# The weighted sum of expert rows in four column strips instead of two, with ScalarE turning the rotation back

## The chip, the cores and the metric

The kernel runs on one core of a Trainium2 chip. The metric is the device time of one execution in microseconds (us). Everything is float32.

## The reference, cut to what matters

The program is one layer of a decoder trunk over 1024 prompt tokens and 64 sample tokens, width 1024. A mixer (projections, a gated recurrence, a short convolution, attention into 256 memory tokens, an output projection) is followed by a layer norm that gives `x1`. Then comes PEER, a retrieval of single-neuron experts:

```
e = ...                                   # 16 experts of 16384 for each token and each of 8 heads
g = softmax(top_s)                        # their gates
act = gelu(einsum('td,thkd->thk', x1, u_tab[e]))
f   = einsum('thk,thkd->td', g * act, v_tab[e])
y   = layernorm(alpha * x1 + f)
```

Each token reads 128 rows `u` and 128 rows `v` of 1024 floats. The change touches only the last two lines: the sum over `v` rows and the final layer norm.

## The kernel before, in words

The 1088 tokens form nine tiles: eight of 128 and a last one of 64. The work on experts runs in 1088 *slots*; a tile of 128 tokens has 128 slots. One slot handles one head for 8 tokens: 8 tokens times 16 experts are 128 expert rows on 128 partitions.

For slot n, in order:

- GpSimd (line 671) issues one indirect DMA of 128 rows of 8 KB (`u` and `v` of an expert side by side), 1 MB in all, into `ring[n % 8]`. It first waits until slot n-8 is used (semaphore `used`), so that the ring holds eight gathers.
- VectorE (line 1525) multiplies the `u` half with the replicated tokens `xrep` and sums: 128 dot products (`dots`).
- ScalarE (lines 1126, 1130, 1135) makes gelu, times the gate, and spreads it with a mask to a 128x32 weight `wset` (`sets`).
- TensorE (`combine`, line 940) multiplies that weight by the `v` half and accumulates in PSUM. The 32 output rows are a quarter (a *strip* of 32 partitions) of the tile's sum, which lives in banks 0 and 1 (128 x 1024). The 1024 columns go as two products of 512; the second one writes the strip two places further on, so the right half of the sum is rotated by 64 partitions. In the trace a float32 product is two MATMUL instructions, so a slot has four. The last product of the slot raises `used`.

Each engine walks the slots in its own program order. The mixer of the later tokens is spread over slots 0 to about 600 by a plan written out by hand (`PLAN`, one step per slot): after its slot work each engine does the plan's steps for that slot (`mix`). SyncE works through a plan of its own (weights, `x1` loads, `y` stores).

At the end of a tile (slot number `TILE_END`, 128 k), VectorE's `finish` (line 1476) runs in pieces behind the dot products of the following slots. Its first piece comes behind the dot product of slot `TILE_END`+2: alpha times `x1` plus the sum, out of PSUM into `yout` (line 1480), then `res_done`. TensorE's first `combine` of the next tile waits for `res_done`, as it overwrites the same banks. The other pieces take bn_stats, three small copies that undo the rotation of the statistics (1487 to 1489), the aggregate, ScalarE's square root (line 1112), a reciprocal, two small copies for the rotated half (1496, 1497), and four scale-and-add instructions over 512 columns (1502, 1508). SyncE loads `x1` rotated and stores `y` turned back, in three DMAs each (two for the last tile's store).

`replicate` (line 924) spreads 8 tokens of `x1` over 128 partitions with two products, and ScalarE copies them to `xrep` (line 1108), once per group of up to eight slots.

Of the kernel before, what the change touches and what calls it, by code (L numbers as in the profile page):

```python
# [27 lines left out]
HALF = D // 2  # L28
WIN = 3
# [328 lines left out]
def build(nc, A, O):  # L358
# [64 lines left out]
    bsr = sb("bsr", [P, 12])  # L423
    mv = sb("mv", [P, 4])
    mvr = sb("mvr", [P, 4])
# [27 lines left out]
    kbank, xr, ybank = bank[3], ps[:, 6 * 512:8 * 512], ps[:, 0:D]  # L453
# [11 lines left out]
    sq_mm, prep_done, uexp_done, dve_c = sem("sq_mm"), sem("prep_done"), sem("uexp_done"), sem("dve_chain")  # L465
    k_mm, r_in, r_exp, e_ready, g_ready, sel_mm, idx_ready, gT_ready = (
# [36 lines left out]
    def quad(t, c):  # L503

        return (c if t < TILES else c % 2), ((c + 2) % 4 if t < TILES else c % 2 + 2)
# [22 lines left out]
    def _(sp):  # L528
        HP = P // 2

# [23 lines left out]
        def load_x1(t):  # L554

            r0 = t * P
            sp.wait_ge(st_x1[t % 3], 16 * (t // 3 + 1))
            sp.dma_start(x1b[t % 2][:, 0:HALF], O["x1"][r0:r0 + P, 0:HALF]).then_inc(ld_x1b[t % 2], 16)
            sp.dma_start(x1b[t % 2][0:HP, HALF:], O["x1"][r0 + HP:r0 + P, HALF:]).then_inc(ld_x1b[t % 2], 16)
            sp.dma_start(x1b[t % 2][HP:P, HALF:], O["x1"][r0:r0 + HP, HALF:]).then_inc(ld_x1b[t % 2], 16)  # L560

        def store_y(t):

            r0 = t * P
            if t < TILES:
                sp.dma_start(O["y"][r0:r0 + P, 0:HALF], yout[:, 0:HALF]).then_inc(st_y, 16)
                sp.dma_start(O["y"][r0 + HP:r0 + P, HALF:], yout[0:HP, HALF:]).then_inc(st_y, 16)
            else:
                sp.dma_start(O["y"][r0:r0 + HP, 0:HALF], yout[0:HP, 0:HALF]).then_inc(st_y, 16)
            sp.dma_start(O["y"][r0:r0 + HP, HALF:], yout[HP:P, HALF:]).then_inc(st_y, 16)  # L570

# [83 lines left out]
        sp.wait_ge(st_y, 48 * TILES + 32)  # L655
# [21 lines left out]
    def _(pe):  # L677
# [236 lines left out]
        def replicate(g):  # L914

            t, c_, m_, _ = GROUPS_OF[g]
            if g >= 1:
                pe.wait_ge(xr_cp, g)
            if g == 0:
                pe.wait_ge(ld["sel"], 16)  # L920
            pe.wait_ge(ld_x1b[t % 2], 48 * (t // 2 + 1))
            for hf in range(2):
                lo = 32 * ((c_ + 2 * hf) % 4)
                last = mm(xr[:, hf * HALF:(hf + 1) * HALF], sel_s[lo:lo + 32, m_, :],  # L924
                          x1b[t % 2][lo:lo + 32, hf * HALF:(hf + 1) * HALF], start=True, stop=True)
# [38 lines left out]
    def _(act):  # L964
# [144 lines left out]

        def dev2(t):  # L1110
# [10 lines left out]
        for n in range(NSLOT):  # L1121
# [16 lines left out]
            if u:  # L1138
# [7 lines left out]
            mix(n)  # L1146
        dev2(TILES)
# [3 lines left out]
    def _(dve):  # L1151
# [6 lines left out]
        did(V.memset(eps[:, 1:2], LN_EPS))  # L1158
        chain.wait()
        dve.wait_ge(ld["par"], 16)  # L1160
# [312 lines left out]

        HP = P // 2

        def finish(t):

            dve.wait_ge(used, TILE_END[t])
            dve.wait_ge(st_y, 48 * t)
            did(V.scalar_tensor_tensor(yout, x1b[t % 2], ALPHA, ybank, ALU.mult, ALU.add))  # L1480
# [6 lines left out]
            did(V.tensor_copy(bsr[:, 0:6], bst[:, 0:6]))  # L1487
            did(V.tensor_copy(bsr[0:HP, 6:12], bst[HP:P, 6:12]))
            did(V.tensor_copy(bsr[HP:P, 6:12], bst[0:HP, 6:12]))
            chain.wait()  # L1490
            link(V.bn_aggr(mv[:, 0:2], bsr[:, :]))
# [8 lines left out]
            for hf, s_ in ((0, mv), (1, mvr)):  # L1500
                z = yout[:, hf * HALF:(hf + 1) * HALF]
                did(V.scalar_tensor_tensor(z, z, s_[:, 0:1], ln_v[:, 2, hf * HALF:(hf + 1) * HALF], ALU.subtract,
                                           ALU.mult))
            yield
            chain.wait()
            for hf, s_ in ((0, mv), (1, mvr)):
                z = yout[:, hf * HALF:(hf + 1) * HALF]
                did(V.scalar_tensor_tensor(z, z, s_[:, 3:4], ln_v[:, 3, hf * HALF:(hf + 1) * HALF], ALU.mult,
                                           ALU.add))
# [8 lines left out]
        for n in range(NSLOT):  # L1518
# [9 lines left out]
            if t >= 1 and n - TILE_END[t - 1] == 2:  # L1528
# [103 lines left out]
```

## Time and profile before

| | us |
|---|---|
| median of 3 runs | 3273.26 |
| lowest, highest | 3269.31, 3274.66 |
| the profiled execution | 3269.15 |
| its span | 3267.3 |

| engine | busy us | share of the span |
|---|---|---|
| TensorE matmul (PE) | 2525.7 | 77% |
| VectorE (DVE) | 2146.8 | 66% |
| ScalarE (ACT) | 1432.7 | 44% |
| GpSimd (POOL) | 1235.9 | 38% |

The span is the time from the first to the last instruction of the profiled execution. Busy shares are averages over stages. The page also has, for 40 equal slices of the span, the busy tenths of each engine and of the 16 DMA engines, and the clock that TensorE was granted (9 tenths or more mean full clock). "Idle before" is the time that an engine stood still before an instruction, with what ended it.

### The profile page before, as it was taken

The page shows a single profiled execution, that of the slowest core. Times are in us where ns is not written, and L with a number is a line of the kernel's source. Part 1 is how long each engine was busy: PE and PEld are TensorE (multiplying, and loading weights), DVE is VectorE, ACT ScalarE, POOL GpSimd, SP SyncE. Part 2 cuts the span into 40 slices and gives each one's busy share as a digit, 9 for nine tenths or more (in the row PEclk, how much of TensorE's full clock was granted, in tenths as well). Part 3 has the DMA queues.
Part 4 walks back from the last instruction along what each step waited for, and adds up shares of the span by engine and source line. Part 5 has one row for each costly group of instructions (what it writes and reads, how often), then busy time and mean ns, then how long its engine had stood idle before and what let it go on. Part 6 is the DMA issues. An engine that isn't in the chain of part 4 may idle for free.

```text
span 3267.3 us, 36242 instructions
## 1 busy us (share of the span) xinstructions
PE 2525.7 (77%) x10228; PEld 741.7 (23%) x10228; DVE 2146.8 (66%) x4901; ACT 1432.7 (44%) x4042; POOL 1235.9 (38%) x1092
## 2 busy tenths in 40 slices
PE   8889988789787898677887878876676766666675
PEld 4443432222111232122331112321111111110010
DVE  3545767878766567777767666556666666764554
ACT  3415545566434434456544334434444343443343
POOL 0014433344444344444334444343434343443342
PEclk9989998889898899799887988997767677777677
DMA  3449999899999999999989999999999999999997
GB/s 140 164 187 402 420 417 410 321 365 412 420 420 421 416 420 420 407 399 378 405 335 411 420 420 420 417 416 421 421 411 416 418 412 420 411 419 421 411 413 321
DMA packets 199720, 1265.55 MB, mean 387 GB/s; under 512 B 24160, under 2 KB 27488, under 8 KB 59616
## 3 DMA queue, kind: packets, MB, share of 16 engines
q0 software_dynamic: 156672, 1140.92, 85.1%
q1 hardware_dynamic: 42848, 122.32, 9.9%
q8 instruction: 82, 1.34, 0.2%
q14 instruction: 118, 0.97, 0.1%
HBM read 1245.49 MB, written 17.66 MB: 387 GB/s over the span
## 4 chain that ended last, share of the span: by engine, by line
issue 55%; POOL 33%; DMA 6%; PE 2%; DVE 2%; ACT 1%; POOLq 0%; SPq 0%; DVEq 0%; ACTq 0%
POOL arena L671 33%; DMA arena<-in_uv,idxT 5%; DVE arena L1525 1%; PE ps L940 1%; PE ps L698 1%; POOLq L663 0%; PE ps L720 0%; PE ps L924 0%; DMA arena<-in_w_in 0%; PE ps L889 0%; DVE bst L1485 0%; ACT wt L1130 0%; ACT wset L1135 0%; DVE bst L1383 0%; DVE arena L1393 0%
## 5 line engine op out<-in xcount | busy, mean ns | idle before, releaser
L671 POOL DMA_INDIRECT arena<-in_uv,idxT x1088 | 1235.7, 1136 | 2001.1 <-PE ps L940 1727.6
L940 PE MATMUL ps<-arena,wset 128*32 128x512 f32 x4352 | 1403.9, 746 | 659.4 <-ACT wset L1135 601.2
L1525 DVE CUSTOM_DVE_ANT_0 arena<-arena 128x1024 f32<-128x1024 f32 x1088 | 1329.9, 1224 | 838.8 <-DMA arena<-in_uv,idxT 798.6
L1126 ACT ACTIVATE gel<-acts 128x1 f32<-128x1 f32 x1088 | 219.8, 202 | 1403.8 <-DVE acts L1525 1402.1
L940 PEld LDWEIGHTS ps<-arena,wset 128*32 128x32 f32 x4352 | 176.9, 119 | 1600.2 <-ACT wset L1135 1394.1
L1130 ACT ACTIVATE wt<-gel,gT 128x1 f32<-128x1 f32 x1088 | 320.5, 295 | 102.5 <-ACT gel L1126 2.6
L1135 ACT ACTIVATE wset<-arena,wt 128x32 f32<-128x32 f32 x1088 | 349.5, 321 | 36.0
L698 PE MATMUL ps<-arena 128*128 128x384 f32 (+1 forms) x768 | 311.0, 524 | 28.7 <-DMA arena<-in_w_in 15.2
L859 PE MATMUL ps<-arena 128*128 128x128 f32 (+3 forms) x1024 | 294.8, 420 | 9.4 <-DMA arena<-in_wq 7.8
L924 PE MATMUL ps<-arena 32*128 32x512 f32 x704 | 243.8, 774 | 0.2 <-ACT arena L1108 0.2
L859 PEld LDWEIGHTS ps<-arena 128*128 128x128 f32 x1024 | 164.8, 194 | 208.4 <-issue 171.8
L698 PEld LDWEIGHTS ps<-arena 128*128 128x128 f32 x768 | 137.0, 201 | 249.8 <-issue 209.0
L1108 ACT ACTIVATE arena<-ps 128x1024 f32<-128x1024 f32 x176 | 177.3, 1007 | 21.9 <-PE ps L924 21.8
L1126 ACT ACT_TABLE_LOAD x81 | 103.9, 1283 | 5.9 <-DVE acts L1525 4.5
L924 PEld LDWEIGHTS ps<-arena 32*128 32x128 f32 x704 | 62.6, 217 | 154.6 <-issue 152.3
L838 PE MATMUL ps<-arena 128*128 128x512 f32 x160 | 91.7, 656 | 0.0
L1525 DVE DVE_READ_ACCUMULATOR2_ANT acts<- 128x1 f32 x1088 | 89.7, 82 | 0.0
L909 PE MATMUL ps<-consts,eg 128*32 128x16 f32 x2176 | 42.0, 194 | 14.7 <-issue 14.6
L1407 DVE MAX8 val<-ps 128x8 f32<-128x128 f32 x136 | 40.0, 294 | 20.2 <-PE ps L889 20.0
L817 PE MATMUL ps<-arena 128*128 128x512 f32 x96 | 43.1, 610 | 6.1 <-DVEq L1187 6.1
L909 PEld LDWEIGHTS ps<-consts,eg 128*32 128x32 f32 x2176 | 35.6, 120 | 41.3 <-issue 41.0
L1096 ACT ACT_TABLE_LOAD x34 | 43.6, 1283 | 0.6
(171 smaller groups left out, 1514.1 us busy)
## 6 DMA issues: line engine op xcount, KB each, us to landing
arena<-in_wq SPq DMA_DIRECT2D x64, 512.0 KB
arena<-in_w_in SPq DMA_DIRECT2D x48, 512.0 KB
arena<-in_uv,idxT POOLq DMA_INDIRECT x1088
arena<-in_w_outs SPq DMA_DIRECT2D x16, 512.0 KB
arena<-scratch_q SPq DMA_DIRECT2D x30, 256.0 KB
arena<-in_x_tok SPq DMA_DIRECT2D x9, 512.0 KB, 8.1
scratch_x<-arena SPq DMA_DIRECT2D x9, 512.0 KB
arena<-in_w_out SPq DMA_DIRECT2D x1, 4096.0 KB, 13.6
```

The lines of the kernel that those rows point to most:

```text
L671: pool.indirect_dma_start(out=ring[n % RING], out_offset=None, in_=A["uv"], in_offset=bass.IndirectOffsetOnAxis(ap=idxT[t % 2][:, col:col ...
L698: last = mm(out_, w_[:, kk, :], x_[:, kk, :], start=kk == 0, stop=kk == KD - 1)
L838: last = mm(bank[MB[ti]], y_, w_[:, k2, :], start=k == 0, stop=k == KD - 1)
L859: last = mm(o_[:, 0:hi - lo], w_[:, k, :], x8(zone2, b)[:, k, lo:hi], start=k == 0, stop=k == KD - 1)
L909: last = mm(kbank[32 * jj:32 * jj + 32, o:o + 16].rearrange("p (c m) -> p c m", c=4), eg[:, e0 + 16 - 16 * e:e0 + 48 - 16 * e], pick[:, 2 ...
L924: last = mm(xr[:, hf * HALF:(hf + 1) * HALF], sel_s[lo:lo + 32, m_, :], x1b[t % 2][lo:lo + 32, hf * HALF:(hf + 1) * HALF], start=True, sto ...
L940: last = mm(ps[r0:r0 + 32, hf * HALF:(hf + 1) * HALF], wset[n % SETS][:, :], v[:, hf * HALF:(hf + 1) * HALF], start=first, stop=final)
L1108: A_(xrep[g % 2], xr, ACT.Copy).then_inc(xr_cp, 1)
L1126: A_(gel[:, n % COLS:n % COLS + 1], acts[:, n % COLS:n % COLS + 1], ACT.Gelu).then_inc(gelus, 1)
L1130: A_(wt[:, n % COLS:n % COLS + 1], gel[:, n % COLS:n % COLS + 1], ACT.Copy, scale=gT[t % 2][:, col:col + 1]).then_inc(weights, 1)
L1135: A_(wset[n % SETS][:, :], masks[:, m_, :], ACT.Copy, scale=wt[:, n % COLS:n % COLS + 1]).then_inc(sets, 1)
L1525: V.tensor_tensor_reduce(out=ring[n % RING][:, 0:D], in0=ring[n % RING][:, 0:D], in1=xrep[g % 2], scale=1.0, scalar=0.0, op0=ALU.mult, op1 ...
```

## The change

- `combine` makes four products of 256 columns, each in another strip (c, c+1, c+2, c+3 modulo 4), instead of two of 512 in two strips. A slot has eight MATMUL instructions instead of four. The sum's column quarter q is thus rotated by 32 q partitions.
- The accumulation is opened and closed otherwise: ahead of a tile's first slot, two products of a zero 128x128 weight with 512 columns start banks 0 and 1; behind its last slot two more such products stop them, and the last of these raises `used`. All others run with `start=False, stop=False`.
- New `take_y` on ScalarE, behind its work for slot `TILE_END`+1 (and once at the end): 11 copies of 256 columns move the sum from PSUM to `yout`, turning each quarter back. It waits for `used` of the tile's last slot, and raises `y_cp`, for which TensorE's first slot of the next tile waits now.
- `finish` starts one slot later (`TILE_END`+3), waits for `y_cp` and adds from `yout` instead of PSUM. The small copies for the rotation are gone, and the four instructions over 512 columns are two over 1024.
- `x1` and `y` lie unturned: one DMA for each load and each store. `replicate` takes both halves from the same 32 partitions.

```diff
         def load_x1(t):
-            r0 = t * P
             sp.wait_ge(st_x1[t % 3], 16 * (t // 3 + 1))
-            sp.dma_start(x1b[t % 2][:, 0:HALF], O["x1"][r0:r0 + P, 0:HALF]).then_inc(ld_x1b[t % 2], 16)
-            sp.dma_start(x1b[t % 2][0:HP, HALF:], O["x1"][r0 + HP:r0 + P, HALF:]).then_inc(ld_x1b[t % 2], 16)
-            sp.dma_start(x1b[t % 2][HP:P, HALF:], O["x1"][r0:r0 + HP, HALF:]).then_inc(ld_x1b[t % 2], 16)
+            load(ld_x1b[t % 2], x1b[t % 2], O["x1"][t * P:(t + 1) * P, :])
...
         def combine(n):
             t, c_, m_, h, g, i = SLOT[n]
             pe.wait_ge(sets, n + 1)
-            quads = 4 if t < TILES else 2
-            first = m_ == 0 and h == 0 and c_ < quads
-            final = m_ == 3 and h == (7 if t < TILES else 3) and c_ >= 4 - quads
-            if n and SLOT[n - 1][0] != t:
-                pe.wait_ge(res_done, t)
             v = ring[n % RING][:, D:2 * D]
-            for hf in range(2):
-                r0 = 32 * quad(t, c_)[hf]
-                last = mm(ps[r0:r0 + 32, hf * HALF:(hf + 1) * HALF], wset[n % SETS][:, :],
-                          v[:, hf * HALF:(hf + 1) * HALF], start=first, stop=final)
+            if n == 0 or SLOT[n - 1][0] != t:
+                if t:
+                    pe.wait_ge(y_cp, t)
+                for hf in range(2):
+                    mm(bank[hf], zero[:, :], ln[:, 0:HALF], start=True, stop=False)
+            for q in range(4):
+                r0 = 32 * ((quad(t, c_) + q) % 4)
+                last = mm(ps[r0:r0 + 32, q * QRT:(q + 1) * QRT], wset[n % SETS][:, :], v[:, q * QRT:(q + 1) * QRT],
+                          start=False, stop=False)
+            if n == TILE_END[t] - 1:
+                for hf in range(2):
+                    last = mm(bank[hf], zero[:, :], ln[:, 0:HALF], start=False, stop=True)
             last.then_inc(used, 1)
...
+        def take_y(t):
+            act.wait_ge(used, TILE_END[t])
+            act.wait_ge(yo_ready, t)
+            act.wait_ge(st_y, 16 * t)
+            A_(yout[:, 0:QRT], ps[:, 0:QRT], ACT.Copy)
+            for q, w_ in ((1, 32), (2, 64), (3, 32)):
+                for r0 in range(0, P, w_):
+                    lo = (r0 + 32 * q) % P
+                    last = A_(yout[r0:r0 + w_, q * QRT:(q + 1) * QRT], ps[lo:lo + w_, q * QRT:(q + 1) * QRT], ACT.Copy)
+            last.then_inc(y_cp, 1)
...
+            if t >= 1 and n - TILE_END[t - 1] == 1:
+                take_y(t - 1)
...
         def finish(t):
-            dve.wait_ge(used, TILE_END[t])
-            dve.wait_ge(st_y, 48 * t)
-            did(V.scalar_tensor_tensor(yout, x1b[t % 2], ALPHA, ybank, ALU.mult, ALU.add))
+            dve.wait_ge(y_cp, t + 1)
+            did(V.scalar_tensor_tensor(yout, x1b[t % 2], ALPHA, yout, ALU.mult, ALU.add))
...
-            if t >= 1 and n - TILE_END[t - 1] == 2:
+            if t >= 1 and n - TILE_END[t - 1] == 3:
                 closing = finish(t - 1)
```

## Rows read from the trace of the kernel before

**Rows 1.** The page: busy times, DMA engines in 40 slices (tenths), queues.
```profile
PE 2525.7 (77%) x10228; PEld 741.7 (23%) x10228; DVE 2146.8 (66%) x4901; ACT 1432.7 (44%) x4042; POOL 1235.9 (38%) x1092
...
DMA  3449999899999999999989999999999999999997
...
q0 software_dynamic: 156672, 1140.92, 85.1%
q1 hardware_dynamic: 42848, 122.32, 9.9%
```
**Rows 2.** Waits: waiting group, what it waited for, us, times, longest.
```profile
POOL arena L671 <- PE ps L940: 1727.6, 972, 17.9
...
PE ps L940 <- DVEq L1482: 38.4, 8, 7.1
```
**Rows 3.** Stretches of 50 us: busy times, PE clock, DMA share, GB/s.
```profile
600.00:650.00 50.00, 40.05 (x186) 13.45 (x182) 35.86 (x79) 29.83 (x66) 14.66 (x14) 0.84 0.83 289
650.00:700.00 50.00, 38.21 (x179) 12.09 (x180) 43.10 (x100) 31.36 (x70) 18.55 (x15) 0.86 0.87 334
...
1650.00:1700.00 50.00, 38.98 (x146) 18.41 (x145) 29.37 (x85) 14.05 (x40) 13.44 (x13) 0.76 0.83 313
...
2500.00:2550.00 50.00, 32.13 (x104) 5.09 (x100) 30.61 (x75) 19.18 (x64) 18.91 (x20) 0.80 1.01 420
```
**Rows 4.** Timeline of TensorE, two slots at either clock: start, us.
```profile
2498.98 1.92 PE L940 MATMUL ps<-arena,wset 128*32 128x512 f32 x4 [0.55 <-ACT wset L1135]
...
2506.48 1.05 PE L940 MATMUL ps<-arena,wset 128*32 128x512 f32 x4 [1.06 <-ACT wset L1135]
```
**Rows 5.** Waits of TensorE from 560 to 700 us, columns as rows 2.
```profile
PE ps L940 <- ACT wset L1135: 27.1, 15, 3.9
```
**Rows 6.** Timeline around the end of the eighth tile (slot 1024).
```profile
3094.76 1.92 PE L940 MATMUL ps<-arena,wset 128*32 128x512 f32 x4
...
3097.99 0.32 ACT L1135 ACTIVATE wset<-arena,wt 128x32 f32<-128x32 f32 x1
...
3099.73 1.22 DVE L1480 SCALAR_TENSOR_TENSOR arena<-arena,ps 128x1024 f32<-128x1024 f32 x1
...
3101.15 4.15 PE L940 MATMUL ps<-arena,wset 128*32 128x512 f32 x12 [4.46 <-DVEq L1482]
...
3103.34 0.94 POOL L671 DMA_INDIRECT arena<-in_uv,idxT  x1 [5.20 <-PE ps L940]
```
**Rows 7.** Short stretches at the tile ends 128, 256 and 1024, as rows 3.
```profile
636.00:640.00 4.00, 4.00 (x8) 1.25 (x7) 2.96 (x11) 0.00 (x0) 1.01 (x1) 0.57 0.66 229
994.00:998.00 4.00, 3.74 (x6) 0.72 (x6) 2.64 (x6) 0.90 (x4) 0.94 (x1) 0.51 1.03 424
...
3102.00:3106.00 4.00, 4.00 (x16) 1.04 (x12) 2.87 (x7) 1.64 (x6) 1.92 (x3) 0.75 0.40 115
```
**Rows 8.** Timeline: full-array products, eight in a row, and one after a pause.
```profile
23.05 7.03 PE L720 MATMUL ps<-arena 128*128 128x512 f32 x16
...
994.26 1.92 PE L940 MATMUL ps<-arena,wset 128*32 128x512 f32 x4 [5.66 <-DVEq L1482]
996.11 2.03 PE L838 MATMUL ps<-arena 128*128 128x512 f32 x2
```
**Rows 9.** Timeline: two ScalarE copies out of PSUM, back to back.
```profile
44.94 0.66 ACT L1007 ACTIVATE arena<-ps 128x256 f32<-128x256 f32 x2 [2.31 <-PE ps L727]
```
**Rows 10.** Groups by line: busy us, mean ns of one, idle before.
```profile
L1007 ACT ACTIVATE arena<-ps 128x256 f32<-128x256 f32 x2 | 0.7, 380 | 2.3 <-PE ps L727 2.3
```
**Rows 11.** Timeline of the end.
```profile
3254.54 1.92 PE L940 MATMUL ps<-arena,wset 128*32 128x512 f32 x4 [1.41 <-ACT wset L1135]
3256.51 1.22 DVE L1480 SCALAR_TENSOR_TENSOR arena<-arena,ps 128x1024 f32<-128x1024 f32 x1 [3.00 <-PE ps L940]
3257.87 1.29 DVE L1485 BATCH_NORM_STATS2 bst<-arena 128x6 f32<-128x512 f32 x2
...
3263.13 0.75 DVE L1508 SCALAR_TENSOR_TENSOR arena<-arena,mvr 128x512 f32<-128x512 f32 x1
3263.96 0.47 SPq L569 DMA_DIRECT2D out_y<-arena  x1
```

More of the change, by code:

```diff
@@ L28 @@
 HALF = D // 2
+QRT = D // 4
 WIN = 3
@@ L422, in build @@
     bst = sb("bst", [P, 12])
-    bsr = sb("bsr", [P, 12])
     mv = sb("mv", [P, 4])
-    mvr = sb("mvr", [P, 4])
+    zero = sb("zero", [P, P])
     bst1 = sb("bst1", [P, 12])
@@ L452, in build @@
     MB = [2, 4, 5]
-    kbank, xr, ybank = bank[3], ps[:, 6 * 512:8 * 512], ps[:, 0:D]
+    kbank, xr = bank[3], ps[:, 6 * 512:8 * 512]
     ld = {k: sem("ld_" + k) for k in ("consts", "par", "cvst", "scst", "wrg", "memT", "wkv", "ln", "wout", "keys",
@@ L465, in build @@
     sq_mm, prep_done, uexp_done, dve_c = sem("sq_mm"), sem("prep_done"), sem("uexp_done"), sem("dve_chain")
+    pe_zero, y_cp = sem("pe_zero"), sem("y_cp")
     k_mm, r_in, r_exp, e_ready, g_ready, sel_mm, idx_ready, gT_ready = (
@@ L503, in quad @@
     def quad(t, c):
-        return (c if t < TILES else c % 2), ((c + 2) % 4 if t < TILES else c % 2 + 2)
+        return c if t < TILES else c % 2
     def per(u):
@@ L528, in _ @@
     def _(sp):
-        HP = P // 2
         def load(name, dst, src):
@@ L554, in load_x1 @@
         def load_x1(t):
-            r0 = t * P
             sp.wait_ge(st_x1[t % 3], 16 * (t // 3 + 1))
-            sp.dma_start(x1b[t % 2][:, 0:HALF], O["x1"][r0:r0 + P, 0:HALF]).then_inc(ld_x1b[t % 2], 16)
-            sp.dma_start(x1b[t % 2][0:HP, HALF:], O["x1"][r0 + HP:r0 + P, HALF:]).then_inc(ld_x1b[t % 2], 16)
-            sp.dma_start(x1b[t % 2][HP:P, HALF:], O["x1"][r0:r0 + HP, HALF:]).then_inc(ld_x1b[t % 2], 16)
+            load(ld_x1b[t % 2], x1b[t % 2], O["x1"][t * P:(t + 1) * P, :])
         def store_y(t):
[L564 to L570, printed above, removed]
+            rows = min(P, NT - t * P)
+            sp.dma_start(O["y"][t * P:t * P + rows, :], yout[0:rows, :]).then_inc(st_y, 16)
         def load_q(u):
@@ L654, in _ @@
         sp.wait_ge(st_state, 16)
-        sp.wait_ge(st_y, 48 * TILES + 32)
+        sp.wait_ge(st_y, 16 * (TILES + 1))
     @block.gpsimd
@@ L920, in replicate @@
                 pe.wait_ge(ld["sel"], 16)
-            pe.wait_ge(ld_x1b[t % 2], 48 * (t // 2 + 1))
+            pe.wait_ge(ld_x1b[t % 2], 16 * (t // 2 + 1))
             for hf in range(2):
-                lo = 32 * ((c_ + 2 * hf) % 4)
+                lo = 32 * c_
                 last = mm(xr[:, hf * HALF:(hf + 1) * HALF], sel_s[lo:lo + 32, m_, :],
@@ L947, in _ @@
             mix(v)
+        pe.wait_ge(pe_zero, 1)
+        pe.wait_ge(ld["ln"], 16)
         u = 0
@@ L1146, in _ @@
             mix(n)
+        take_y(TILES)
         dev2(TILES)
@@ L1158, in _ @@
         did(V.memset(eps[:, 1:2], LN_EPS))
+        did(V.memset(zero[:, :], 0.0))
         chain.wait()
+        dve.nop().then_inc(pe_zero, 1)
         dve.wait_ge(ld["par"], 16)
@@ L1472, in copy_idx @@
             V.tensor_copy(idxT[t % 2][:, k * 32:k * 32 + 32], kbank[:, 0:32]).then_inc(idx_ready, 1)
-        HP = P // 2
         def finish(t):
-            dve.wait_ge(used, TILE_END[t])
-            dve.wait_ge(st_y, 48 * t)
-            did(V.scalar_tensor_tensor(yout, x1b[t % 2], ALPHA, ybank, ALU.mult, ALU.add))
+            dve.wait_ge(y_cp, t + 1)
+            did(V.scalar_tensor_tensor(yout, x1b[t % 2], ALPHA, yout, ALU.mult, ALU.add))
             chain.wait()
@@ L1486, in finish @@
             chain.wait()
[L1487 to L1491, printed above, removed]
+            link(V.bn_aggr(mv[:, 0:2], bst[:, :]))
             dve.nop().then_inc(v2_done, 1)
@@ L1495, in finish @@
             link(V.reciprocal(mv[:, 3:4], mv[:, 2:3]))
-            did(V.tensor_copy(mvr[0:HP, :], mv[HP:P, :]))
-            did(V.tensor_copy(mvr[HP:P, :], mv[0:HP, :]))
-            chain.wait()
+            link(V.scalar_tensor_tensor(yout, yout, mv[:, 0:1], ln_v[:, 2, :], ALU.subtract, ALU.mult))
             yield
[L1500 to L1509, printed above, removed]
+            did(V.scalar_tensor_tensor(yout, yout, mv[:, 3:4], ln_v[:, 3, :], ALU.mult, ALU.add))
             chain.wait()
```

## Prediction, made before the changed kernel ran

> **What bounds the kernel now.** I read the page's busy line first: TensorE leads with 77%, which tempts one to call it the bound [rows 1]. The line of DMA slices beside it says otherwise: from the fourth slice on nearly every one is at nine tenths or more, and the two queues together fill 95% of the span [rows 1]. The stretches confirm it: late in the kernel 420 GB/s at a share of 1.01 while TensorE, VectorE and ScalarE all have room [rows 3]. So the gathers set the pace: one of 1 MB every 2.5 us (1.0486 MB at 420 GB/s). GpSimd waits for TensorE to free a ring slot 1727.6 us in all, which costs nothing as long as the DMA queue still has issued gathers [rows 2]. What is worth anything is therefore only time in which the DMA engines are short of gathers. I find three such places after the start:
>
> - the mixer stretches: from 600 to 700 us (shares 0.83 and 0.87 against 1.01, so 9 + 7 = 16 us lost), and again from 1650 to 1700 us (0.83, 9 us) [rows 3]; most of the second is GpSimd's longest wait, 17.9 us [rows 2], behind a load of attention values that the change does not touch;
> - the tile ends: TensorE waits for `res_done` 38.4 us over eight times [rows 2]. At slot 1024 the DMA share falls to 0.40 for 4 us; at slot 128 to 0.66; at two more to about 0.9; at the four others it stays at 1.01 or above, as at slot 256 [rows 7];
> - the tail, 13 us from the last slot's product to the end [rows 11].
>
> **The change part by part.**
>
> *Four strips.* A slot's products take 1.05 us at 2.4 GHz and 1.92 us at 1.2 GHz [rows 4]. Two passes of 512 columns follow one another in each strip, and the two strips run beside each other; the rest, about 0.18 us, is the drain. Taken away the drain, half of the columns per strip leave 0.87/2 + 0.18 = 0.62 us, and 1.06 us at the lower clock, if four strips run beside each other as two do. The trace before has no four wide strips, so the bounds are 0.62 and, if only two run at a time, 1.05. I take 0.62. That is 0.43 to 0.86 us off each slot. In the DMA-bound stretches it only lets a ring slot go 0.4 to 0.9 us earlier and buys nothing. Where the mixer makes the gathers short, TensorE is 76 to 80% busy at a clock of 0.84 to 0.86 [rows 3], and between 560 and 700 us (40 slots) it waited for ScalarE's weight in only 15 [rows 5]: in the other 25 it was itself late. With 0.5 us for each of these, two thirds of it on the path, I take 8 us of the 16 back, and 2 us in the second stretch: -10 us. The bounds are 0 (VectorE, 43 of 50 us busy, bounds it too) and -18 (all of the first).
>
> *The pause at a tile end.* Worked out at slot 1024 [rows 6]. Before: the last product ends at 3096.7, VectorE's addition at 3100.95, TensorE restarts at 3101.15, the first new slot is used at 3103.1 and GpSimd issues at 3103.34. After, step by step:
>
> 1. The old tile's last slot starts at 3094.76 and takes 1.06, its two stopping zero products follow. A full-array product of 512 columns takes 7.03/8 = 0.88 us at 2.4 GHz; one at 1.2 GHz, behind the pause at slot 256, took 2.03 with its drain [rows 8], so two take 1.75 or 3.5 us. Here the clock is low: `used` comes at about 3099.3.
> 2. ScalarE has ended slot 1025's weight at 3098.31 and waits until 3099.4. Its copies: two of 128x256 out of PSUM take 0.66 together and one alone 0.38, so the second adds 0.28 [rows 9, 10]. Eleven take 0.38 + 10 x 0.28 = 3.2 us. No row has 32 partitions; if time went with partitions the eleven would be no more than four full copies, 1.2 us, and if nothing overlapped they would be 4.2. I take 3.2, as the nearest row is one of the same columns. `y_cp` at 3102.7.
> 3. TensorE then makes two starting zero products. After such a pause it runs at the lower clock: the granted clock is 0.51 in the stretch behind slot 256 [rows 7], and the first slot took 1.92 there too [rows 8]. So 3.4 us, then the slot's 0.9: used at 3107.0 instead of 3103.1, 3.9 us later.
>
> Where the last slot runs at the higher clock (five of the eight ends), step 1 hides behind ScalarE's weight, and the delay is 3.3 + 3.4 + 1.0 after that weight against 2.8 + 1.9, thus 3.0 us. Over eight ends about 26 us. At the four hungry ends all of it is lost, 14; at the four others I take half of 12, since each keeps some queue; the earlier release of ring slots gives back 0.5 at each. 14 + 6 - 4 = 16 us. Bounds: 5 (zero products at the higher clock, 1.7 less each, and all cover used) and 26.
>
> Queued behind the new waits: on ScalarE the gelu of slot `TILE_END`+2 and those after it, 3 to 4 us late, caught up at 1.0 us of work per 2.5 us slot while TensorE stands anyway; on VectorE the dot product of slot `TILE_END`+4, behind an addition that waits at most some 0.5 us for `y_cp`; on SyncE the `x1` load, some 2.5 us later behind `res_done`, and the weights behind it, which are issued two uses ahead and have 8 steps of cover.
>
> The Trainium skill, "TensorEngine Tiling (Array Packing)", section Performance Considerations, warns that column tiling speeds up TensorE and leaves the emptying of PSUM, which can become the bottleneck, and advises to share it between ScalarE and VectorE. Here that is the pause: 3.2 us on one engine against VectorE's single 1.22. By that advice, with VectorE taking half of the copies, y_cp would come about 1.6 us earlier and the sum be some 8 us less.
>
> *The start.* Two zero products ahead of slot 0, a memset and the wait for `ln`: TensorE waits there for the weights of slot 0 anyway, and SyncE loads `sel`, for which it already waits, behind `ln`. I take 0; without that cover it would be 2 us.
>
> *DMAs of x1 and y.* Three become one with rows of 4 KB. The hardware queue takes 323 us of all engines for 122.32 MB, 2.64 us per MB, the gathers 2780/1140.9 = 2.44 [rows 1]. About 9 MB could gain 0 to 2 us: -1.
>
> *The tail* [rows 11]. From 3254.54: slot 1.0 and stopping products 3.5 (low clock) give 3259.0; copies 3.2 and a handover, 3262.3; addition 1.3, statistics 1.3, aggregate 0.25, square root 0.3 and its handovers, reciprocal 0.2; then two instructions of 1.28 instead of four of 0.75. VectorE ends at about 3268.4 instead of 3263.9, +4.5; one DMA issue instead of two gives back 0.5. +4 us; 2 with the higher clock.
>
> **Sum.** 16 + 4 - 10 - 1 = +9 us on the profiled execution's 3269.15 gives 3278. The median of the runs shown is 4.1 above that execution, so 3282 us.
>
> **The rivals.**
>
> - *The mixer decides, faster.* If TensorE is the whole cause of the hungry mixer stretches, and the zero products run at full clock as the gathers' queues cover most pauses: -18 + 5 + 2 - 1 = -12, 3261 us. For it: TensorE is the busiest engine there [rows 3]. Against: VectorE is as busy from 650 to 700 us, and the clock behind each pause was low. It decides from 15 us regained on.
> - *Only two strips run at a time.* Then the slot stays at 1.05, nothing comes from the mixer, and the ends lose their 4 us of relief: 16 + 4 + 4 - 1 = +23, 3296 us. For it: two strips are all that the trace shows. Against: they do run beside each other fully.
> - *Covered.* The four ends that are not hungry pay nothing, and the mixer gives as much as the ends and the tail take: 10 + 4 - 13 - 1 = 0, 3273 us.
> - *The clock.* TensorE with less to do is granted the lower clock more often. The late stretch shows 0.80, with 32 of 50 us busy [rows 3]. The Trainium skill, "TensorE: Matmul & The Clock Gate", section "The HAM clock gate", says that the low clock is the default and that activity lifts it; by that rule the mixer's products could slow. In rows: if from 600 to 700 us the clock fell from 0.85 to 0.75, 78 us of TensorE work would grow by some 10 and take back what the strips give: 16 + 4 - 1 = +19 in all, 3292 us.
>
> **How the numbers follow.** Main case (3275 to 3289) 0.45; covered 0.2; faster 0.17; two strips 0.08; clock 0.1. About 0.2% (6.5 us) is what a measurement of this kernel can tell from no change. Faster than that: 0.20; within: 0.27; slower: 0.53. The range for 8 in 10 is 3260 to 3298.
>
> **What would show it.** Right: eight MATMULs of a slot in about 0.62 us; VectorE's wait for `y_cp` small; TensorE's idle before the first zero product at a tile end 5 to 6 us, and GpSimd's gap at slot 1032 near 9 us instead of 5.2; DMA shares of the 50 us stretches with tile ends lower; from 600 to 700 us higher than before; the last product to the end 17 us instead of 13. Wrong: slots at 1.05; zero products that cost 1.7 us a pair at the tile ends; eleven copies in under 2 us; the mixer stretches at a share of 1.0, or lower than before.

## The result, and the profile of the changed kernel

| kernel | us, median of 5 | lowest, highest | ratio to before, 95% |
|---|---|---|---|
| before | 3270.92 | 3269.31, 3274.66 | |
| after | 3288.48 | 3282.43, 3292.06 | 1.0048 [1.0034, 1.0063] |

The change costs 17.6 us where 9 were forecast. Timed once more it cost less, 1.0036 [1.0024, 1.0048] (the run `r9_after_again` below), so 12 to 18 us is what there is to explain.

The page of the kernel after: the span, busy times, granted clock and DMA slices, the hardware queue, and four groups of instructions (busy us, mean ns, idle before), the last of them from the view of groups by line.

```profile
span 3289.2 us, 45093 instructions
PE 2433.6 (74%) x14652; PEld 921.3 (28%) x14652; DVE 2136.3 (65%) x4839; ACT 1473.8 (45%) x4141; POOL 1238.4 (38%) x1092
PEclk9988987788798799688777878885555555555555
DMA  3449999799999999999999999999999999999997
q1 hardware_dynamic: 40048, 122.31, 9.7%
L931 PE MATMUL ps<-arena,wset 128*32 128x256 f32 x8704 | 936.1, 521 | 734.4 <-ACT wset L1143 721.5
L915 PE MATMUL ps<-arena 32*128 32x512 f32 x704 | 499.1, 843 | 1.0 <-ACT arena L1104 1.0
L928 PE MATMUL ps<-arena,zero 128*128 128x512 f32 x36 | 31.6, 1028 | 44.1 <-ACT arena L1115 38.5
L1115 ACT ACTIVATE arena<-ps 32x256 f32<-32x256 f32 (+1 forms) x90 | 33.9, 377 | 1.1
```

TensorE is busy for only 92 us less than in [rows 1], though the slots' products take 936.1 us where they took 1403.9 before. One group, whose length the prediction never prices, takes 255 us more. It is `replicate`, the two products that spread tokens of `x1` over all partitions. The same group in the page of the kernel before:

```profile
L924 PE MATMUL ps<-arena 32*128 32x512 f32 x704 | 243.8, 774 | 0.2 <-ACT arena L1108 0.2
```

A slot's eight products at the higher clock, timeline of the kernel after:

```profile
247.47 0.64 PE L931 MATMUL ps<-arena,wset 128*32 128x256 f32 x8
```

The stretches of 50 us of the kernel after (busy times, clock, DMA share, GB/s), to be held against [rows 3]:

```profile
600.00:650.00 50.00, 42.59 (x216) 16.53 (x212) 37.93 (x86) 26.73 (x62) 14.26 (x12) 0.66 0.76 286
650.00:700.00 50.00, 34.24 (x165) 11.95 (x164) 35.53 (x93) 30.52 (x70) 17.03 (x14) 0.82 0.84 320
1650.00:1700.00 50.00, 44.10 (x228) 24.77 (x224) 25.77 (x72) 18.11 (x51) 15.34 (x13) 0.71 0.89 343
2500.00:2550.00 50.00, 30.49 (x240) 9.98 (x240) 27.69 (x61) 17.52 (x60) 21.31 (x21) 0.53 1.01 421
```

The reader is to see that from 600 to 700 us the DMA share is 0.76 and 0.84 where it was 0.83 and 0.87. The stretch that the strips were to feed got hungrier; in the profile of `r9_after_again`, the same kernel, the two shares are 0.72 and 0.91. At 1650 us the share rose, from 0.83 to 0.89. Late in the kernel the clock fell from 0.80 to 0.53 and the DMA engines are as full as before.

The end of the tile at slot 1024, timeline (start, us, engine and line, idle before):

```profile
3107.24 1.08 PE L931 MATMUL ps<-arena,wset 128*32 128x256 f32 x8
3108.25 3.78 PE L935 MATMUL ps<-arena,zero 128*128 128x512 f32 x4
...
3109.59 0.32 ACT L1143 ACTIVATE wset<-arena,wt 128x32 f32<-128x32 f32 x1
3112.07 0.39 ACT L1111 ACTIVATE arena<-ps 128x256 f32<-128x256 f32 x1 [2.15 <-PE ps L935]
...
3112.46 3.87 ACT L1115 ACTIVATE arena<-ps 32x256 f32<-32x256 f32 x10
3116.48 3.50 PE L928 MATMUL ps<-arena,zero 128*128 128x512 f32 x4 [4.45 <-ACT arena L1115]
3119.91 1.50 PE L931 MATMUL ps<-arena,wset 128*32 128x256 f32 x24
3120.85 1.99 POOL L662 DMA_INDIRECT arena<-in_uv,idxT  x1 [7.61 <-PE ps L931]
```

From the end of ScalarE's weight for slot 1025 to GpSimd's issue behind the first new slot: 3120.85 - 3109.91 = 10.94 us, before 3103.34 - 3098.31 = 5.03 [rows 6]. That is 5.9 more; 3.9 were forecast. GpSimd's own gap there is 7.61 us, before 5.20; near 9 was forecast.

### The profile page after: what moved, and what is told of

Its sections match the earlier page's. It is cut to its first block, busy times and chain, and to the rows that moved or that the text cites. A ratio compares the mean times of both kernels' runs of the same rounds, so it can differ in the third digit from the quotient of the medians.

```text
span 3289.2 us, 45093 instructions
## 1 busy us (share of the span) xinstructions
PE 2433.6 (74%) x14652; PEld 921.3 (28%) x14652; DVE 2136.3 (65%) x4839; ACT 1473.8 (45%) x4141; POOL 1238.4 (38%) x1092
## 3 DMA queue, kind: packets, MB, share of 16 engines
q1 hardware_dynamic: 40048, 122.31, 9.7%
## 4 chain that ended last, share of the span: by engine, by line
issue 58%; POOL 33%; DMA 4%; PE 3%; DVE 1%; ACT 1%; POOLq 0%; SPq 0%; DVEq 0%; ACTq 0%
POOL arena L662 33%; DMA arena<-in_uv,idxT 3%; PE ps L689 1%; DVE arena L1520 1%; POOLq L654 0%; PE ps L931 0%; PE ps L711 0%; ACT arena L1115 0%; PE ps L915 0%; PE ps L935 0%; DMA arena<-in_w_in 0%; PE ps L928 0%; PE ps L829 0%; DVE arena L1502 0%; DVE bst L1495 0%
## 5 line engine op out<-in xcount | busy, mean ns | idle before, releaser
L931 PE MATMUL ps<-arena,wset 128*32 128x256 f32 x8704 | 936.1, 521 | 734.4 <-ACT wset L1143 721.5
L931 PEld LDWEIGHTS ps<-arena,wset 128*32 128x32 f32 x8704 | 210.7, 128 | 1505.7 <-ACT wset L1143 1233.8
L915 PE MATMUL ps<-arena 32*128 32x512 f32 x704 | 499.1, 843 | 1.0 <-ACT arena L1104 1.0
L689 PE MATMUL ps<-arena 128*128 128x384 f32 (+1 forms) x768 | 347.3, 576 | 27.0 <-DMA arena<-in_w_in 15.8
L915 PEld LDWEIGHTS ps<-arena 32*128 32x128 f32 x704 | 157.8, 247 | 235.7 <-issue 232.0
L689 PEld LDWEIGHTS ps<-arena 128*128 128x128 f32 x768 | 152.3, 222 | 184.7 <-issue 149.0
L850 PEld LDWEIGHTS ps<-arena 128*128 128x128 f32 x1024 | 166.9, 196 | 126.7 <-issue 93.5
L829 PE MATMUL ps<-arena 128*128 128x512 f32 x160 | 97.9, 696 | 0.0
L928 PE MATMUL ps<-arena,zero 128*128 128x512 f32 x36 | 31.6, 1028 | 44.1 <-ACT arena L1115 38.5
L808 PE MATMUL ps<-arena 128*128 128x512 f32 x96 | 44.5, 626 | 6.1 <-DVEq L1200 6.1
L880 PEld LDWEIGHTS ps<-arena 128*128 128x128 f32 x256 | 39.9, 238 | 32.3 <-issue 30.2
```

What stands on the lines that cost most here:

```text
L689: last = mm(out_, w_[:, kk, :], x_[:, kk, :], start=kk == 0, stop=kk == KD - 1)
L808: last = mm(o_, x8(zone2, b)[:, k, ti * P:(ti + 1) * P], w_out[:, k, half * HALF:(half + 1) * HALF], start=k == 0, stop=k == KD - 1)
L829: last = mm(bank[MB[ti]], y_, w_[:, k2, :], start=k == 0, stop=k == KD - 1)
L850: last = mm(o_[:, 0:hi - lo], w_[:, k, :], x8(zone2, b)[:, k, lo:hi], start=k == 0, stop=k == KD - 1)
L931: last = mm(ps[r0:r0 + 32, q * QRT:(q + 1) * QRT], wset[n % SETS][:, :], v[:, q * QRT:(q + 1) * QRT], start=False, stop=False)
```

## The experiments

My theory when I had seen this: four causes act at once. The strips give something back in the mixer stretches; `replicate`, the 11 copies and the zero products each take something. The rival to each is that the piece is hidden behind the gathers, as most of TensorE's time is [rows 1]. All ratios are to the kernel before on the same chip, and the intervals are at 95%.

### Replicate: put alone into before, taken out of after

In `replicate` both products had read different partitions of `x1`, since its right half lay turned; now both read the same 32. One line each way. In both kernels the right half of a group's tokens thus comes from other tokens, so their outputs are not the reference's.

```diff
  # r1_before_rep_one_group, from before
-                lo = 32 * ((c_ + 2 * hf) % 4)
+                lo = 32 * c_
  # r4_after_rep_two_groups, from after
-                lo = 32 * c_
+                lo = 32 * ((c_ + 2 * hf) % 4)
```

> The kernel before with one edit: replicate takes both halves of x1 from the same 32 partitions, as the changed kernel does (so the right half of the replicated tokens is that of other tokens). Theory A: this is the term that the prediction left out. The two products of replicate no longer run beside each other, 176 of them grow from 1.13 to 1.98 us at 2.4 GHz (2.08 to 3.77 at 1.2), TensorE gets some 200 us more work, and the mixer stretches lose 4 to 9 us: 3275 to 3280 us. Rival B: the extra work lies beside gathers everywhere, 3271 us, no change; then the hungry mixer stretches of the changed kernel come from its zero products and pauses alone.

> The changed kernel with replicate's right half read from the partitions two strips further on, so that its two products run in two row groups again (the right half is that of other tokens). Theory A: 5 to 10 us less, 3279 to 3284, and the DMA share from 550 to 700 us back above 0.85. Rival B (beside gathers everywhere): no change, 3288.

Measured: put into before, 1.0083 [1.0066, 1.0100], 27 us slower. Taken out of after, 0.9969 [0.9958, 0.9980]; after itself stands at 1.0042 (mean of its two), so 24 us came off. Both expectations had the direction and a third of the size, 4 to 10 us. The group's rows of `r1_before_rep_one_group` and `r4_after_rep_two_groups`, by line:

```profile
L924 PE MATMUL ps<-arena 32*128 32x512 f32 x704 | 437.2, 749 | 0.2 <-ACT arena L1108 0.2
```
```profile
L915 PE MATMUL ps<-arena 32*128 32x512 f32 x704 | 273.9, 864 | 2.2 <-ACT arena L1104 2.2
```

The mean of one instruction hardly tells them apart, 749 and 864 ns: with two beside each other each is long. The busy sum does. One `replicate` at full clock, timeline of before and of `r1_before_rep_one_group`:

```profile
320.53 1.13 PE L924 MATMUL ps<-arena 32*128 32x512 f32 x4
```
```profile
341.64 1.98 PE L924 MATMUL ps<-arena 32*128 32x512 f32 x4
```

At the lower clock it is 2.08 and 3.78 (nearly all of the 176 take one of the two, in either kernel). Stretches of before, then of `r1_before_rep_one_group`:

```profile
350.00:400.00 50.00, 49.90 (x265) 21.84 (x263) 36.25 (x97) 26.25 (x69) 22.20 (x17) 1.00 1.02 420
400.00:450.00 50.00, 47.04 (x252) 21.32 (x250) 34.31 (x93) 22.51 (x63) 19.76 (x17) 1.00 1.02 418
```
```profile
350.00:400.00 50.00, 49.78 (x240) 22.33 (x240) 30.16 (x80) 21.85 (x57) 17.46 (x15) 1.00 1.00 397
400.00:450.00 50.00, 49.81 (x240) 22.08 (x239) 31.05 (x80) 23.82 (x62) 18.28 (x15) 1.00 0.98 375
```

TensorE had next to nothing free there already in before. By the starts of the slots' dot products this execution loses 14 us between slots 32 and 64 (about 325 to 425 us), another 7 between slots 440 and 495, and from slot 512 to the end only 4 more. So in before, `replicate` is hidden in the long DMA-bound part and not where TensorE is full.

In the changed kernel the price falls elsewhere. The same stretch of after, then a later one of `r4_after_rep_two_groups`:

```profile
400.00:450.00 50.00, 44.59 (x318) 23.03 (x310) 34.50 (x92) 23.11 (x64) 20.24 (x16) 1.00 1.02 419
```
```profile
650.00:700.00 50.00, 33.36 (x179) 12.23 (x182) 44.33 (x103) 31.86 (x71) 19.31 (x16) 0.83 0.95 371
```

With the shorter slots, TensorE has room from 400 to 450 us even with the slow `replicate`, and the DMA engines are full. Up to slot 64 after and `r4_after_rep_two_groups` are within 0.4 us of each other; at slot 256 after is 15.2 us behind it and at slot 512 21.5 (`r9_after_again`: 5.6 and 15.8). So there the time goes in the mixer stretches from about 500 to 850 and from 1350 to 1750 us. The stretches from 550 to 700 us alone do not separate the kernels: their mean share is 0.82 in after, 0.87 in `r9_after_again` and 0.88 in `r4_after_rep_two_groups`.

The Trainium skill, "TensorE: Matmul & The Clock Gate", section "Part 3: Packing small matmuls — row/col tiling", draws small products that run beside each other as tiles in different row groups of the array, 32 rows each. The rows of these runs agree: 1.13 us for two groups and 1.98 for one.

### Zero products

`r2_after_no_zero` leaves out the four zero products of a tile; the sum is the same. The first product into each strip of each bank carries the start flag, the last one the stop flag. Since a strip is entered by its left or right quarter of the bank first, depending on `c_`, the flags follow both:

```diff
-                for hf in range(2):
-                    mm(bank[hf], zero[:, :], ln[:, 0:HALF], start=True, stop=False)
+            begin, end_ = m_ == 0 and h == 0, m_ == 3 and h == (7 if t < TILES else 3)
+            hi = 3 if t < TILES else 2
...
+                first = begin and c_ < hi and (c_ == 0 or q % 2 == 1)
+                final = end_ and c_ > 3 - hi and (c_ == 3 or q % 2 == 0)
-                          start=False, stop=False)
-            if n == TILE_END[t] - 1:
-                for hf in range(2):
-                    last = mm(bank[hf], zero[:, :], ln[:, 0:HALF], start=False, stop=True)
+                          start=first, stop=final)
```

> The changed kernel without the zero products: the first real product into each strip of a bank has start=True, the last one stop=True, which computes the same sum. Theory A: each pair cost 3.5 to 3.8 us at 1.2 GHz, one pair at the start and one in the tail whole, two pairs at each tile end of which half is covered: 3.8 + 3.8 + 8 x 2 = 23 us less at most, I expect 12 to 18 less, 3271 to 3277 us. Rival B: the pauses at the tile ends are covered by the queue of gathers and only start and tail give anything: 7 us less, 3281 us.

Measured: 1.0004 [0.9994, 1.0015], 12 us off after's 1.0042.

The Trainium skill, "PSUM — Partial Sum Buffer", in its section on the matmul accumulator, says that a start flag clears the bank's written bits in the quadrants of 32 partitions that the product touches, and nothing of the data. The flags above are placed by that. No row of a run here shows these bits.

### Copies

`r3_after_two_copies` takes the sum with two copies of full height. The sum stays unturned, so its output is not the reference's.

```diff
-            A_(yout[:, 0:QRT], ps[:, 0:QRT], ACT.Copy)
-            for q, w_ in ((1, 32), (2, 64), (3, 32)):
...
+            for hf in range(2):
+                last = A_(yout[:, hf * HALF:(hf + 1) * HALF], bank[hf], ACT.Copy)
```

> The changed kernel with the 11 copies of take_y replaced by two of 128x512, which leave the sum unturned (its columns' rows are permuted in y). 11 copies took 4.3 us in the trace, two should take 1.1. Theory A: 3.2 us less in the tail and 8 x 1 to 3.2 at the tile ends: 8 to 15 less, 3274 to 3280. Rival B: ends covered, 3 us less, 3285.

Measured: 0.9971 [0.9949, 0.9992], 23 us off after, though with a wide interval (16 to 30), where 8 to 15 were expected. Its timeline at slot 1024:

```profile
3096.77 3.25 PE L935 MATMUL ps<-arena,zero 128*128 128x512 f32 x4
...
3100.06 1.09 ACT L1112 ACTIVATE arena<-ps 128x512 f32<-128x512 f32 x2 [1.63 <-PE ps L935]
3101.29 1.95 PE L928 MATMUL ps<-arena,zero 128*128 128x512 f32 x4 [1.27 <-ACT arena L1112]
```

3.2 us shorter copies also bring a starting pair of 1.95 instead of 3.50 us: TensorE stood still for 1.27 us instead of 4.45, and the granted clock is 1.00 from 3101 to 3103 us where it is 0.57 from 3116 to 3120 in after. Over the whole kernel the starting pairs take 19.4 us instead of 31.6. The copies' price therefore includes part of the zero products' price.

Two kernels, each timed once, ask why 11 copies take 4.26 us and not 3.2. Both leave the sum unturned, and the second takes the copies in another order.

```diff
  # r8_unshifted_copies, from after
-                    lo = (r0 + 32 * q) % P
+                    lo = r0
  # r11_copies_in_pairs, from r8
-            for q, w_ in ((1, 32), (2, 64), (3, 32)):
-                for r0 in range(0, P, w_):
-                    lo = r0
+            for r0, q, w_ in [(r, q, 32) for r in (0, 32, 64, 96) for q in (1, 3)] + [(0, 2, 64), (64, 2, 64)]:
+                for lo in [r0]:
```

> The changed kernel with take_y's 11 copies of the same sizes, but each from the partitions that it writes (the sum stays unturned). The trace of the changed kernel has ten of them in 3.87 us, 0.39 apart, where two copies of 128x256 stood 0.28 apart before. If the shift between partitions costs, they come back to 0.28 and take_y to 3.2 us. Rival: it is the short copies of 32 partitions or the place in PSUM itself, and they stay at 0.39.

> The changed kernel with its 11 copies unshifted and ordered so that two in a row read and write the same 32 partitions (other columns). Theory A: a copy of ScalarE overlaps the one before it only where both are on the same partitions, so the spacing alternates between 0.28 and 0.39 us and the ten take about 3.5 us instead of 3.84. Rival B: short copies never overlap, 3.84 as before.

The full copy and the ten behind it at the end of `r8_unshifted_copies`, then of `r11_copies_in_pairs`:

```profile
3266.77 0.38 ACT L1111 ACTIVATE arena<-ps 128x256 f32<-128x256 f32 x1 [4.88 <-PE ps L935]
3267.05 3.84 ACT L1115 ACTIVATE arena<-ps 32x256 f32<-32x256 f32 x10
```
```profile
3279.09 0.38 ACT L1111 ACTIVATE arena<-ps 128x256 f32<-128x256 f32 x1 [4.88 <-PE ps L935]
3279.37 3.37 ACT L1114 ACTIVATE arena<-ps 32x256 f32<-32x256 f32 x10
```

Reading and writing the same partitions changes next to nothing for the ten (3.84 against 3.87), so the shift isn't the cause. The order is: with neighbours on the same partitions, steps of 0.28 and 0.37 us alternate. In the order of after every copy is on other partitions than the one before, and each step is 0.38 to 0.40. The whole times, 3282.49 and 3294.95, are single ones and say nothing.

### Strips alone, and a version with both

`r5_strips_alone` has the edits of `r2_after_no_zero`, `r3_after_two_copies` and `r4_after_rep_two_groups` together (so neither its sum nor its replicated tokens are the reference's). What is left of the change is the strips, ScalarE's two copies, `finish` in its new place and with fewer instructions, and the single DMAs. No run has the strips with nothing else.

> The changed kernel with all three costs taken away at once: no zero products, two copies of 128x512 instead of 11 (the sum stays unturned), replicate in two row groups (the right half is that of other tokens). What is left of the change is the four strips. Theory A (the strips themselves help where the mixer makes gathers short, as predicted with 10 us): the three savings add up in part, 3235 to 3255 us, well below the kernel before. Rival B (the strips give nothing; the three savings overlap in the same pauses): 3262 to 3272 us.

Measured: 0.9923 [0.9907, 0.9939], 25 us faster than before. It also stands 15 us (9 to 21) under `r4_after_rep_two_groups`, from which it differs by the zero products and the copies alone: this is their joint price once `replicate` is out of the way. Its stretches, behind one of before:

```profile
1500.00:1550.00 50.00, 38.59 (x204) 13.73 (x202) 34.68 (x83) 34.56 (x84) 21.53 (x17) 0.93 0.92 358
```
```profile
650.00:700.00 50.00, 33.88 (x239) 13.39 (x240) 43.06 (x95) 31.03 (x73) 17.72 (x14) 0.83 0.93 352
1500.00:1550.00 50.00, 39.36 (x260) 16.68 (x259) 40.36 (x107) 32.49 (x86) 24.14 (x21) 0.86 1.00 406
2500.00:2550.00 50.00, 27.73 (x218) 7.80 (x218) 39.07 (x100) 21.23 (x65) 20.00 (x20) 0.50 1.01 419
```

From 650 to 700 us the DMA share is 0.93 where it was 0.87 [rows 3], at 1500 it is 1.00 against 0.92. And with a late clock of 0.50 this is the fastest kernel of the study.

`r6_halves_turned` computes the reference with the strips. `x1` and `y` lie turned by halves as before, so that `replicate` reads two groups; the flags are those of `r2_after_no_zero`. ScalarE turns only the odd quarters, and VectorE adds the even ones straight from PSUM. `r10_halves_turned_early` takes the sum one slot earlier. `r7_before_finish_one_earlier` does that alone in before.

```diff
  # r6_halves_turned, from before: take_y, and the head of finish
+            for r0 in range(0, P, 32):
+                lo = (r0 + 32) % P
+                last = A_(y4[r0:r0 + 32, :, 1, :], p4[lo:lo + 32, :, 1, :], ACT.Copy)
+            last.then_inc(y_cp, 1)
...
+            did(V.scalar_tensor_tensor(y4[:, :, 0, :], x4[t % 2][:, :, 0, :], ALPHA, p4[:, :, 0, :], ALU.mult, ALU.add))
+            chain.wait()
+            dve.nop().then_inc(y_a, 1)
+            yield
+            did(V.scalar_tensor_tensor(y4[:, :, 1, :], x4[t % 2][:, :, 1, :], ALPHA, y4[:, :, 1, :], ALU.mult, ALU.add))
  # r10_halves_turned_early, from r6
-            if t >= 1 and n - TILE_END[t - 1] == 1:
+            if t >= 1 and n - TILE_END[t - 1] == 0:
                 take_y(t - 1)
...
-            if t >= 1 and n - TILE_END[t - 1] == 2:
+            if t >= 1 and n - TILE_END[t - 1] == 1:
                 closing = finish(t - 1)
  # r7_before_finish_one_earlier, from before
-            if t >= 1 and n - TILE_END[t - 1] == 2:
+            if t >= 1 and n - TILE_END[t - 1] == 1:
                 closing = finish(t - 1)
```

> The kernel before with four strips, no zero products, x1 and y rotated by halves as before so that replicate keeps its two row groups, and only the second and fourth quarters turned: four ScalarE copies of 32 partitions by 2x256, then VectorE adds the two other quarters straight out of PSUM. It computes the reference. Theory A: it keeps most of what the strips give: 3250 to 3265 us, faster than both kernels. Rival B: four copies of 512 columns and VectorE's 0.7 behind them make the pause as long as before, and the strips give nothing: 3270 to 3275.

> The run with halves rotated and four copies, with take_y behind slot TILE_END's weight instead of TILE_END+1's and VectorE's addition behind the dot product of TILE_END+1: the pause of TensorE at each tile end should be 1 to 2.5 us shorter. Theory A (pauses at tile ends are still paid in part): 2 to 8 us less than that run's 3266, so 3258 to 3264. Rival B (the strips' earlier release of ring slots covers the rest): the same 3266 within 2 us.

> The kernel before with VectorE's addition behind the dot product of slot TILE_END+1 instead of TILE_END+2: the pause of TensorE at a tile end gets up to 2.5 us shorter, nothing else changes. Theory A (pauses at the four hungry ends are paid whole): 4 to 9 us less, 3265 to 3270. Rival B (the queue of gathers covers them): no change, 3274.

> The changed kernel itself on the chip of this call, as the base for the runs that take parts of it away: 1.0034 to 1.0063 times the kernel before, as measured, so 3285 to 3295 us.

| kernel | us, median | ratio to before, 95% |
|---|---|---|
| `r6_halves_turned` | 3266.26 | 0.9979 [0.9970, 0.9988] |
| `r10_halves_turned_early` | 3264.43 | 0.9977 [0.9968, 0.9986] |
| `r7_before_finish_one_earlier` | 3270.98 | 0.9989 [0.9980, 0.9999] |
| `r9_after_again` | 3286.24 | 1.0036 [1.0024, 1.0048] |

TensorE's waits for VectorE's addition at the eight tile ends, in `r6_halves_turned` and in `r10_halves_turned_early` (us, times, longest), against 38.4 us in [rows 2]:

```profile
PE ps L945 <- DVEq L1499: 44.7, 8, 7.8
```
```profile
PE ps L945 <- DVEq L1499: 24.9, 8, 4.6
```

and in `r7_before_finish_one_earlier`:

```profile
PE ps L940 <- DVEq L1482: 16.8, 8, 4.7
```

20 us less waiting did not move the time by anything that the intervals of the two versions can tell. In before, 21.6 us less waiting brought 3.6 us (interval 0.3 to 6.5) where 4 to 9 were expected. So most of the pauses of before is covered by the gathers that are queued, and a small part may be paid. Both versions beat before and after. `r10_halves_turned_early` is 7.5 us faster than before, and that much of the 25 us of `r5_strips_alone` is left once the sum is turned and each tile end carries four copies and two half additions.

## Why the prediction was right or wrong, point by point

The number fell into the forecast range, at about twice the 9 us, by luck: two large errors cancel. The sum was 16 + 4 for the ends and the tail, -10 for the strips and -1 for the DMAs, +9. The runs, taken one after another, show -25 for the strips with what came with them (`r5_strips_alone`), +15 for zero products and copies (`r4_after_rep_two_groups` against it) and +24 for `replicate` (after against `r4_after_rep_two_groups`): +14. The cost of the tile ends and the tail is the part that was foreseen.

Where each kernel stands against before, by the start of a slot's dot product (us, profiled executions; r9 is `r9_after_again`, and so on). Slot 0 itself varies by up to 5, and two executions of one kernel, after and r9, differ by up to 10, so that only large steps within a column mean something:

| slot | after | r9 | r1 | r2 | r4 | r5 | r10 |
|---|---|---|---|---|---|---|---|
| 64 | +5.6 | +4.5 | +20.0 | +6.2 | +5.2 | -2.1 | +2.2 |
| 128 | +12.2 | +4.8 | +22.2 | +12.7 | +3.4 | -2.4 | +1.9 |
| 256 | +16.4 | +6.8 | +20.3 | +13.0 | +1.2 | -8.4 | -3.6 |
| 384 | +15.3 | +6.1 | +20.2 | +12.1 | +0.4 | -9.9 | -3.8 |
| 512 | +11.8 | +6.1 | +27.5 | +6.5 | -9.7 | -23.3 | -13.4 |
| 1024 | +11.6 | +6.2 | +31.0 | +3.3 | -11.7 | -25.5 | -10.4 |
| 1087 | +15.9 | +10.7 | +31.6 | +4.8 | -9.6 | -23.8 | -9.1 |

- **Four strips: the duration right, the worth undersized.** A slot takes 0.64 us at full clock and 1.08 at the lower one; 0.62 and 1.06 were forecast. The rival with only two strips at a time fell. The mis-sized term is the -10 us for the mixer stretches, with 18 as the most: with everything else taken off, the change brings 25 us. Of its two parts, the 8 us for the first stretch came out about right (6.3 from slot 64 to 256 in r5). The 2 us for the second did not: from slot 384 to 512, some 1355 to 1740 us, r5 gains 13.4, r4 10.1 and r10 9.6. The prediction had given that stretch to a load of attention values by a wait that isn't there (see the start, below), and it read 50 us of a hungry time that is wider: before has a share of 0.92 from 1500 to 1550, too.
- **The diff's last line: the step that was missing.** "`replicate` takes both halves from the same 32 partitions" stands in the change and has no term in the sum. It costs 24 us in after and 27 in before. Put into before, half of that is lost from 325 to 425 us, where TensorE is full and which the prediction did not read. In after, most of it is lost in the mixer stretches, which the prediction did read: there the longer `replicate` takes back most of what the strips give.
- **The mixer stretches as seen in after** (shares 0.76 and 0.84) looked like the clock rival: the clock was 0.66 and 0.82 there. But `r9_after_again` has a share of only 0.72 at a clock of 0.82 from 600 to 650 us, and `r5_strips_alone` runs from 650 to 700 at 0.83 with a share of 0.93, and late at 0.50 with no loss. The clock alone isn't the cause; it does make `replicate` and the zero pairs longer, 3.78 us each at the lower one.
- **Steps 1 and 3 of the tile end** (zero products of 3.5 us and 3.4): right, 3.78 and 3.50.
- **Step 2, the copies: undersized.** 4.26 us instead of 3.2, just over the prediction's upper bound of 4.2. The row that gave 0.28 a copy [rows 9] had two copies on the same partitions; ten of these eleven are not. At slot 1024 the pause came out 2.0 us longer than forecast, and 1.1 of that is the copies.
- **The ends together: nearly right in the sum, not in its parts.** 16 us forecast, and 4 for the tail. Zero products and copies together cost 15 (9 to 21), start and tail included; 6.6 of them are the tail, 18.5 us in `r4_after_rep_two_groups` and 11.9 in `r5_strips_alone`. Taken off singly, with the slow `replicate` still there, they bring 12 and 23: they share one pause, as the starting pair of 1.95 us showed. The table tells where it is paid. From slot 512 to 1024 lie four tile ends, for which the prediction had some 8 us (two of them, at 768 and 896, charged in full); after and r9 lose nothing there (-0.2 and +0.1). That is the rival "covered", in part. From slot 1024 to 1087 they lose 4.3 and 4.5, where 3.4 were forecast.
- **VectorE's wait for `y_cp`: wrong.** The addition was to wait 0.5 us at most. It waits 2.5 us in the mean at six tile ends, besides 10.2 us in the tail, and the dot product behind it is held up too:

```profile
DVE arena L1490 <- ACT arena L1115: 25.0, 7, 10.2
```

- **The start: wrong in the mechanism.** It was put at 0 because TensorE waits for slot 0's weights anyway. But the zero products stand behind that wait, not ahead of it. Timeline of the kernel after:

```profile
240.43 3.78 PE L928 MATMUL ps<-arena,zero 128*128 128x512 f32 x4 [5.60 <-ACT wset L1143]
244.14 1.08 PE L931 MATMUL ps<-arena,wset 128*32 128x256 f32 x8
...
245.52 0.94 POOL L662 DMA_INDIRECT arena<-in_uv,idxT  x1 [20.56 <-PE ps L931]
```

  TensorE waits 5.60 us for ScalarE's weight, and then 3.8 us pass before slot 0. GpSimd's wait for a free ring slot grew from 17.87 to 20.56 us. That it costs time in the end isn't shown: r2 has no such products and is not ahead of after at slot 64. GpSimd's wait corrects a reading too. The prediction put the longest wait of [rows 2], 17.9 us, into the stretch at 1650; by the timeline of before it ends at the start, and the longest one at 1650 is 11.43:

```profile
239.75 1.18 POOL L671 DMA_INDIRECT arena<-in_uv,idxT  x1 [17.87 <-PE ps L940]
...
1672.70 0.94 POOL L671 DMA_INDIRECT arena<-in_uv,idxT  x1 [11.43 <-PE ps L940]
```

- **The tail.** Timeline of the kernel after:

```profile
3270.41 1.08 PE L931 MATMUL ps<-arena,wset 128*32 128x256 f32 x8 [1.36 <-ACT wset L1143]
3271.43 3.78 PE L935 MATMUL ps<-arena,zero 128*128 128x512 f32 x4
3275.24 0.38 ACT L1111 ACTIVATE arena<-ps 128x256 f32<-128x256 f32 x1 [4.88 <-PE ps L935]
3275.64 3.87 ACT L1115 ACTIVATE arena<-ps 32x256 f32<-32x256 f32 x10
3279.54 1.23 DVE L1490 SCALAR_TENSOR_TENSOR arena<-arena 128x1024 f32<-128x1024 f32 x1 [10.16 <-ACT arena L1115]
```

  From the last slot's product to the end it is 3289.2 - 3270.41 = 18.8 us against 12.8 in [rows 11]: 6.0 more, 4 forecast. Of the difference 1.1 is the copies again.
- **The copies shared between two engines.** The prediction valued this at some 8 us. `r6_halves_turned` shares them, but changes `replicate` and the zero products too, so the share's own price stays open.
- **DMAs of x1 and y.** The hardware queue went from 42848 packets to 40048 and from 9.9% to 9.7%; no run took this edit alone, so its -1 us stays unproved.

In sum, the two measurements of after have +14 between them, 1.0048 and 1.0036 with intervals that overlap. Removed jointly, the three others bring 39 us (1.0042 to 0.9923), removed singly 24 + 12 + 23 = 59. That copies and zero products share pauses is shown; why the two bring more while `replicate` is slow, 35 singly against 15 jointly without it, stays open, and the wide interval of `r3_after_two_copies` may be part of it. How much of the 25 us is the strips' alone, and how much belongs to the edits that came with them, stays open too.

## What to carry to other kernels

Price every line of a diff by the instructions that it touches, those whose count stays the same above all: an operand's partitions alone made 176 replications 0.85 to 1.7 us longer each. When a layout is made plain to read, ask which products had run beside each other because it wasn't. And when one engine serves both a DMA-bound and an engine-bound part, read the stretches of the whole span before sizing a gain: what is hidden in one is paid in full in the other. Read them again in the changed kernel, as the stretch that was engine-bound before (350 to 450 us here) need not be so after.

## What the hardware showed that I had not expected

- Two products of 32 rows and 512 columns take 1.13 us together when they read different 32 partitions and 1.98 when they read the same ones (2.08 and 3.78 at the lower clock).
- A ScalarE copy of 256 columns out of PSUM starts 0.28 us behind the one before it when both are on the same partitions and 0.37 to 0.40 us when not. Its own length hardly depends on its height: copies of 32 and 64 partitions last 377 ns in the mean of after, one over 128 partitions 380 [rows 10].
- With the strips TensorE is granted half of full speed for the whole last third of the kernel, where before it had 0.6 to 0.8; `r5_strips_alone` shows the same and loses nothing by it: from slot 512 to 1087 it goes from 23.3 to 23.8 us ahead of before, and the DMA share is 1.01 from 2500 to 2550 us. The page of `r5_strips_alone`:

```profile
PEclk9998988788787798588776878875555555555555
```
